# Layer norms by summing additions and ScalarE squares in a two-layer decoder step, with copies, weight loads and a table load moved

## The chip, the cores and the metric

The kernel runs on one core of a Trainium2 chip, as one program. The metric is device time in microseconds (us) of one execution; less is better. Engines are TensorE (PE, its weight loads PEld), VectorE (DVE), ScalarE (ACT), GpSimd (POOL) and SyncE (SP, which here only issues DMAs).

## What is computed

Two layers on 512 prompt tokens and 64 sample tokens of width 1024, all in fp32. Layer 0 mixes tokens by causal pooling and a spatial gate, layer 1 by a recurrence (RWKV-7) and latent attention (paged cache for the samples). Each mixer, and after it each mixture of experts (16 experts of width 256, two for each token), ends in a residual norm, so there are four:

```python
x = layernorm(ALPHA * x + mixer(x), g0, b0)
x = layernorm(ALPHA * x + moe(x),   g1, b1)

def layernorm(x, g, b):            # over the 1024 features of a token
    mu = x.mean(-1)
    var = mean((x - mu) ** 2)
    return (x - mu) * rsqrt(var + 1e-5) * g + b
```

## The kernel before

**Tiles.** The 576 tokens lie in five row tiles: four of 128 prompt tokens and one, number 4, of the 64 sample tokens. A norm works on one row tile at a time, a token in each partition, its 1024 features side by side in `acc`; the result goes to `x`. TensorE then turns the tile (features to the partitions, `turn_x`, L1167 to L1176, line L1174) and ScalarE copies it from PSUM to `xT` (`copy_xT`, L1864, line L1868), from where the next matrix products take it.

**The four norms.** The code numbers them k = 0 to 3 (two for each layer). Each is made of these pieces on VectorE: `row_stats` (L2184: two statistics passes of 512 columns, an aggregation, and L2190, which adds epsilon to the variance), `center` (L2202: subtract the mean, multiply by g), and `affine` (L2217: a reciprocal, L2221, and two half passes, L2224, that multiply by it and add b). Between them ScalarE takes the root (`norm`, L1870, line L1873). The wait for the variance is in front of the root; ScalarE's table of functions must hold Sqrt then, and loads of tables are placed by the compiler.

**After a mixer** (k = 0 and 2). TensorE makes the output products, half of the columns at a time (`half_output`, L1183; `both_halves`, L1194, for the sample tile), VectorE adds them to ALPHA times x (L2233, L2242) and runs the norm; the order of TensorE's work is written out in `FRONT` and `FRONTS` (L228 to L232). For tile 4 nothing is left to do beside its norm. From its turned form come the last router logits (L1208), then routing on VectorE, then the lists by which GpSimd gathers each expert's rows (L1015), and only then the experts begin. In layer 1, tile 0's norm is spread over the last steps of attention (`ATTENTION`, pieces "stats", "scale", "affine").

**The experts.** `own_tokens` (L1254) runs the sixteen on their gathered tokens (L1279 and L1303); a second branch, `every_expert`, serves crowded experts and isn't taken here. A branch is chosen on each engine by If and Else. Weights come in blocks of 1024 KB, all issued by SP: five ring slots (`slot`) and eight spare places serve as one list of thirteen, and a block is loaded when the product that last read its place is done (L992 to L995).

**The join of the layers** (k = 1). Expert outputs go to DRAM (L1913), GpSimd gathers each token's two rows (L1042), VectorE adds them with their gates (L2432, two for each tile), and the norm follows, tile by tile. SP waits until the gathers of two tiles have landed (L996, L997) and only then loads the first blocks of layer 1, among them the two halves of the latent projection's weights (blocks `("oin", 7)` and `("oin", 8)`). TensorE turns each tile and makes its latent rows (L1426), the first half of them before the next tile is turned. ScalarE's order in `odd` is:

```python
norm(1, 0)
for tile in range(NT):
    if tile + 1 < NT:
        norm(1, tile + 1)
    copy_xT(f"xT{tile}", tile)
    if tile > 0:
        latent_rows(tile - 1)
```

Then comes `PREPARE` (L241; products L1454), and the recurrence.

**The end** (k = 3). Tile 0 is summed by VectorE as at the join; for tiles 1 to 4 TensorE sums in PSUM (L1324, L1332) and VectorE takes the statistics from there (`sum_stats`, L2192). SP stores the tiles.

Of the kernel before, what the change touches and what calls it, by code (L numbers as in the profile page):

```python
# [11 lines left out]
P = 128  # L12
# [44 lines left out]
def constant_table():  # L57
# [25 lines left out]
    put("token", i + P * np.arange(NT)[None, :] * 1.0)  # L83
    put("slots", np.tile(np.arange(CAP) + 1.0, (P, 1)))
# [391 lines left out]
def program(nc, A, outs):  # L476

    ctx = ExitStack()
    with ctx:
# [62 lines left out]
        ln_std = sem("ln_std")  # L542
        ln_left = sem("ln_left")
# [196 lines left out]
        gate2 = view(work, o + 4 * NT, NT, 2)  # L740
        gate_matrix = view(x_t, (NT - 1) * D_MODEL, NT - 1, 2, P)
# [181 lines left out]
        def _(sp):  # L923
# [17 lines left out]
            while n < len(BLOCKS):  # L941
# [31 lines left out]
                if key[0] in ("w_gu", "w_down") and n - NSLOT >= FIRST_EXPERT_BLOCK[key[1]]:  # L973
# [11 lines left out]
                    flag = is_crowded(sp, layer)  # L985
                    with sp.If(flag > 0):
                        for m in rest:
                            load(m, BLOCKS[m - NSLOT][1])
                    with sp.Else():
                        for i in range(2):  # L990
                            sp.wait_ge(xg_loaded[layer][i], 16)
                        for j in range(AHEAD[-1] + 1, 3 * N_EXP):  # L992
                            if j >= NSPARSE:
                                take(sp, ejob(layer, (j - NSPARSE) // 3, "D1" if (j - NSPARSE) % 3 == 2 else "GU"))
                            load_spare(layer, j)  # L995
                        for tile in range(2):  # L996
                            sp.wait_ge(gathered[layer][tile], 32)  # L997
                    n = rest.stop
# [862 lines left out]
        def _(act):  # L1861
# [12 lines left out]

            def router_scores(layer, tile):
# [9 lines left out]
            def mixture(layer):  # L1885
                L = f"{layer}."
                for tile in range(NT):
                    if (layer, tile) != (1, 0):
                        norm(2 * layer, tile)
# [10 lines left out]
                with act.If(flag > 0):  # L1900
# [6 lines left out]
                    if layer == LAYERS - 1:  # L1907
                        for tile in range(NT):
                            norm(2 * layer + 1, tile)
                with act.Else():  # L1910
# [46 lines left out]
                    store_rows(N_EXP - 1)  # L1957
                    if layer == LAYERS - 1:
                        for tile in range(NT):
                            norm(2 * layer + 1, tile)  # L1960
# [37 lines left out]
            def odd():  # L1998
                norm(1, 0)
                for tile in range(NT):  # L2000
                    if tile + 1 < NT:
                        norm(1, tile + 1)
                    copy_xT(f"xT{tile}", tile)
# [109 lines left out]
            def attention(name, at):  # L2113
# [54 lines left out]
                elif name == "scale":  # L2168
                    norm(2, at)
# [11 lines left out]
        def _(dve):  # L2181
            step = stepper(dve, dve_step)

            def row_stats(k, tile):  # L2184
                r = ROWS[tile]
                for half in range(2):
                    i = dve.bn_stats(bn6[0:r, tile, half, :], acc[0:r, tile, 512 * half:512 * half + 512])
                step(i)
                step(dve.bn_aggr(mv[0:r, tile, :], bn6[0:r, tile, :, :]))
                dve.tensor_scalar(rstd[0:r, tile:tile + 1], mv[0:r, tile, 1:2], LN_EPS, None, ALU.add).then_inc(ln_var, 1)  # L2190
# [37 lines left out]
            def add_output(layer, half, tile):  # L2228
# [5 lines left out]
                                              ALU.mult, ALU.add), n)  # L2234
# [663 lines left out]
```

## Time and profile before

| | |
|---|---|
| time, median of 3 runs | 1149.94 us (1149.74 to 1151.49) |
| the profiled execution's own time | 1148.0 us |
| its span, first to last instruction | 1145.8 us |
| PE busy | 1031.4 us (90%) |
| PE weight loads | 681.3 us (59%) |
| DVE busy | 520.1 us (45%) |
| ACT busy | 305.3 us (27%) |
| POOL busy | 107.1 us (9%) |
| mean granted clock of TensorE | 0.946 |

Times in the profile are counted from the first instruction. A row of the timeline gives start, duration, engine, line, operation, output and inputs with their shapes, and how often; in brackets how long the engine had been idle before, and who ended that. The chain is the sequence of work, followed back from the last instruction, that set the end. In the trace one product in fp32 counts as two matmul records.

### The profile page before, as it was taken

The numbers are of one execution on the slowest core, as the hardware profiler recorded it, in microseconds if no ns is written. First come the engines' busy times: TensorE is split into PE (matmuls) and PEld (weight loads), VectorE is DVE, ScalarE is ACT, GpSimd is POOL, SyncE is SP. The second block draws the span as 40 slices with busy tenths as digits, with TensorE's granted clock in tenths as the row PEclk, the third lists the DMA queues.
The fourth block names the chain that finished last, engine by engine and source line by source line (L and its number), as shares of the span: only waits on it lengthen the run. The fifth ranks groups of instructions, "written<-read, shape, count | busy, mean of one in ns | idle before, by whom it ended". The sixth has DMA issues, their size and how long they took to land.

```text
span 1145.8 us, 25479 instructions
## 1 busy us (share of the span) xinstructions
PE 1031.4 (90%) x10346; PEld 681.3 (59%) x10346; DVE 520.1 (45%) x1283; ACT 305.3 (27%) x839; POOL 107.1 (9%) x136
## 2 busy tenths in 40 slices
PE   7999996699997499999899999989999958999975
PEld 3687454466664267777788887456555535666632
DVE  1581236222222746497636663766624362222227
ACT  0102003123333123323334333155430023222320
POOL 0010000200000300000211110301000002000021
PEclk9999997699999599999999998999999967999997
DMA  9663206999993831122322242575353079999845
GB/s 347 254 86 83 87 37 240 287 369 368 371 415 114 275 146 42 71 83 75 91 76 71 76 133 75 178 285 204 123 219 147 19 322 306 375 374 373 357 130 182
DMA packets 79981, 225.33 MB, mean 197 GB/s; under 512 B 9312, under 2 KB 50320, under 8 KB 61296
## 3 DMA queue, kind: packets, MB, share of 16 engines
q1 hardware_dynamic: 64304, 153.29, 37.1%
q0 software_dynamic: 11968, 57.71, 15.4%
q10 hardware_dynamic: 3584, 12.58, 3.0%
q8 instruction: 88, 1.44, 0.5%
q14 instruction: 37, 0.30, 0.1%
HBM read 201.57 MB, written 40.86 MB: 212 GB/s over the span
## 4 chain that ended last, share of the span: by engine, by line
PE 84%; DMA 5%; issue 5%; DVE 4%; ACT 1%; POOL 1%; DVEq 0%; POOLq 0%; SPq 0%; ACTq 0%
PE bank L1279 16%; PE bank L1183 10%; PE bank L1454 9%; PE bank L1303 8%; PE bank L1370 5%; PE bank L1551 4%; PE bank L1389 3%; PE bank L1426 2%; PE bank L1261 2%; DMA ring<-in_stream_dram 1%; PE bank L1804 1%; PE bank L1829 1%; PE bank L1194 1%; DMA xkept<-x 1%; PE bank L1531 1%
## 5 line engine op out<-in xcount | busy, mean ns | idle before, releaser
L1183 PE MATMUL bank<-ring,cat 128*128 128x512 f32 x256 | 112.6, 594 | 1.3 <-ACT cat L1972 1.3
L1454 PE MATMUL bank<-xT,ring 128*128 128x288 f32 x448 | 110.9, 407 | 0.0
L1454 PEld LDWEIGHTS bank<-xT,ring 128*128 128x128 f32 x448 | 84.6, 190 | 23.8 <-issue 1.1
L2408 DVE TENSOR_TENSOR work<-work,bank 128x192 f32<-128x192 f32 x32 | 11.3, 354 | 161.9 <-ACT work L1943 161.9
L1279 PE MATMUL bank<-ring,work 128*32 128x128 f32 (+1 forms) x1344 | 81.7, 316 | 1.0 <-DVE work L2404 1.0
L1183 PEld LDWEIGHTS bank<-ring,cat 128*128 128x128 f32 x256 | 47.5, 190 | 57.2 <-issue 57.2
L2415 DVE COPY work<-bank 64x512 f32<-64x512 f32 x64 | 44.0, 688 | 67.2 <-PE bank L1303 66.7
L1279 PEld LDWEIGHTS bank<-ring,work 128*32 128x32 f32 (+1 forms) x1344 | 56.3, 121 | 24.8 <-issue 11.5
L1370 PE MATMUL bank<-xT,ring 128*128 128x288 f32 x256 | 63.1, 407 | 0.0
L1370 PEld LDWEIGHTS bank<-xT,ring 128*128 128x128 f32 x256 | 48.3, 190 | 13.5 <-issue 0.4
L1943 ACT ACTIVATE work<-bank 128x192 f32<-128x192 f32 x32 | 10.6, 331 | 161.0 <-PE bank L1279 161.0
L1954 ACT COPY work<-bank 32x256 f32<-32x256 f32 x128 | 46.4, 363 | 21.0 <-PE bank L1303 19.8
L1015 POOL DMA_INDIRECT work<-xkept,idx x32 | 29.4, 920 | 206.4 <-PE bank L1261 171.6
L1261 PEld LDWEIGHTS bank<-const,work 96*128 96x128 f32 x256 | 24.5, 151 | 35.2 <-issue 21.5
L2233 DVE SCALAR_TENSOR_TENSOR acc<-x,bank 128x512 f32<-128x512 f32 x16 | 11.0, 687 | 74.4 <-PE bank L1183 74.3
L1261 PE MATMUL bank<-const,work 96*128 96x96 f32 x256 | 30.8, 268 | 12.9 <-DMA work<-xkept,idx 12.9
L1873 ACT ACTIVATE stat<-stat 128x1 f32<-128x1 f32 (+1 forms) x20 | 4.1, 203 | 135.6 <-DVE stat L2190 115.7
L1389 PE MATMUL bank<-ring,xT 128*128 128x512 f32 (+1 forms) x96 | 33.1, 544 | 7.7 <-DMA ring<-in_stream_dram 7.7
L1174 PE MATMUL bank<-const,x 128*128 128x128 f32 (+1 forms) x120 | 17.2, 290 | 21.9 <-DVE x L2224 21.9
L1551 PE MATMUL bank<-ring 64*64 64x64 f32 x944 | 34.0, 219 | 1.3 <-DVE ring L2709 1.1
L1303 PE MATMUL bank<-ring,work 128*32 128x256 f32 (+1 forms) x288 | 35.0, 454 | 0.0
L1426 PE MATMUL bank<-ring,xT 128*128 128x416 f32 (+1 forms) x96 | 29.2, 491 | 4.5 <-DMA ring<-in_stream_dram 4.5
(444 smaller groups left out, 1887.8 us busy)
## 6 DMA issues: line engine op xcount, KB each, us to landing
ring<-in_stream_dram SPq DMA_DIRECT2D x63, 1024.0 KB, 9.4
work<-in_stream_dram SPq DMA_DIRECT2D x16, 1024.0 KB, 14.8
cat<-in_stream_dram SPq DMA_DIRECT2D x16, 1024.0 KB, 17.4
by_batch<-in_pages_dram SPq DMA_DIRECT2D x128, 128.0 KB, 2.4
x<-in_stream_dram SPq DMA_DIRECT2D x12, 1024.0 KB, 17.6
xT<-in_stream_dram SPq DMA_DIRECT2D x12, 1024.0 KB, 15.7
yrows<-work ACTq DMA_DIRECT2D x32, 384.0 KB, 7.7
lnp<-in_ln_dram POOLq DMA_DIRECT2D x4, 1024.0 KB, 10.6
```

What stands on the lines that cost most here:

```text
L1015: pool.indirect_dma_start(out=xg[0:CAP, e % NXG, :], out_offset=None, in_=xkept, in_offset=bass.IndirectOffsetOnAxis(ap=idx[0:CAP, e:e + 1 ...
L1183: i = pe.matmul(bank(n)[0:ROWS[tile], :], cat[:, k, tok(tile)], slot(w[k // 4], 4, 512)[:, k % 4, :], start=(k == 0), stop=(k == KC - 1))
L1261: i = pe.transpose(bank(n, 4, CAP)[:, k, :], xg[0:CAP, e % NXG, P * (4 * g + k):P * (4 * g + k + 1)], ident[0:CAP, 0:CAP])
L1279: i = pe.matmul(by_half[rows * q:rows * q + rows, :, to:to + width], xgT[:, e % 2, k, at:at + rows], w[:, :, width * q:width * q + width], ...
L1303: i = pe.matmul(bank(n)[rows * q:rows * q + rows, 0:width], hTS[:, e % 2, k, at:at + rows], w[:, width * q:width * q + width], start=(k == ...
L1370: i = pe.matmul(bank(n)[:, 0:nn], slot(w, KC, 256)[:, k, P * (m % 2):P * (m % 2) + P], xT[:, k, a:a + nn], start=(k == 0), stop=(k == KC - 1))
L1389: i = pe.matmul(bank(n)[to, 0:cols.stop - cols.start], xT[:, k, tok(tile)], slot(w, 4, 512)[:, k % 4, cols], start=(k == 0), stop=(k == KC ...
L1426: i = pe.matmul(bank(n)[to, 0:cols.stop - cols.start], xT[:, k, tok(tile)], slot(w[q], 4, 512)[:, k % 4, cols], start=(k == 0), stop=(k == ...
L1454: i = pe.matmul(bank(n + s)[:, 0:nn], slot(w, KC, 256)[:, k, P * (m % 2):P * (m % 2) + P], xT[:, k, a:a + nn], start=(k == 0), stop=(k == ...
L1551: i = pe.matmul(bank(n, 4, HD)[rc, j, :], d[a][rc, half, j, :], d[b][rc, half, j, :], start=True, stop=True)
L1954: i = act.copy(yS[WIDE:CAP, (e - 1) % NYS, 256 * q:256 * q + 256], bank(n)[THIN * q:THIN * q + THIN, 0:256])
L2415: i = dve.tensor_copy(yS[0:WIDE, (e - 1) % NYS, 512 * q:512 * q + 512], bank(n)[WIDE * q:WIDE * q + WIDE, :])
```

## The change

- The additions that make `acc` also write the sum of each row into the statistics tile (`accum_out`); `row_mean` makes the mean of it with one small operation. The statistics passes stay in `sum_stats` (the end, tiles 1 to 4); in the crowded branch a reduction takes their place.
- On ScalarE `spread` squares `mean - acc` over the 1024 columns with a sum, waits for that, and takes the root of sum/1024 + epsilon. It stands for `norm` everywhere but for tiles 1 to 4 of the end. The squares themselves go to a part of `work` that nothing reads.
- A root of one constant, behind the store of the last expert's rows in both layers.
- In `odd`, ScalarE copies a turned tile ahead of the next tile's `spread`.
- SP loads the two blocks of latent weights behind the experts' weights, each once the product that last read its place is done, ahead of its wait for the gathers.

```diff
+    put("lneps", np.full((P, 1), LN_EPS))
...
+        squares = [work[:, 10368:10368 + D_MODEL], work[:, 0:D_MODEL]]
...
@@ SP @@
+                    ahead = [BLOCK_AT["oin", q] for q in (8, 7)] if layer == 0 else []
                     with sp.If(flag > 0):
-                        for m in rest:
+                        for m in [*rest, *sorted(ahead)]:
                             load(m, BLOCKS[m - NSLOT][1])
                     with sp.Else():
...
                             load_spare(layer, j)
+                        for m in ahead:
+                            j = max(j for j in range(3 * N_EXP) if j % NSPARSE == (m - FIRST_EXPERT_BLOCK[layer]) % NSLOT)
+                            take(sp, ejob(layer, j // 3, "D1" if j % 3 == 2 else "GU"))
+                            load(m, None)
                         for tile in range(2):
                             sp.wait_ge(gathered[layer][tile], 32)
-                    n = rest.stop
+                    n = rest.stop + len(ahead)
@@ ScalarE @@
+            def spread(k, tile):
+                r = ROWS[tile]
+                act.wait_ge(ln_var, NT * k + tile + 1)
+                act.activation(squares[k % 2][0:r, :], acc[0:r, tile, :], ACT.Square, bias=mv[0:r, tile, 0:1], scale=-1.0,
+                               accum_out=mv[0:r, tile, 1:2]).then_inc(ln_spread, 1)
+                act.wait_ge(ln_spread, NT * k + tile + 1)
+                act.activation(rstd[0:r, tile:tile + 1], mv[0:r, tile, 1:2], ACT.Sqrt, bias=c("lneps", r),
+                               scale=1.0 / D_MODEL).then_inc(ln_std, 1)
...
                     if (layer, tile) != (1, 0):
-                        norm(2 * layer, tile)
+                        spread(2 * layer, tile)
...
                     store_rows(N_EXP - 1)
+                    act.activation(nmr[0:1, 0:1], c("lneps", 1), ACT.Sqrt)
                     if layer == LAYERS - 1:
                         for tile in range(NT):
-                            norm(2 * layer + 1, tile)
+                            (spread if tile == 0 else norm)(2 * layer + 1, tile)
...
             def odd():
-                norm(1, 0)
+                spread(1, 0)
                 for tile in range(NT):
+                    copy_xT(f"xT{tile}", tile)
                     if tile + 1 < NT:
-                        norm(1, tile + 1)
-                    copy_xT(f"xT{tile}", tile)
+                        spread(1, tile + 1)
...
                 elif name == "scale":
-                    norm(2, at)
+                    spread(2, at)
@@ VectorE @@
-            def row_stats(k, tile):
+            def row_mean(k, tile, parts):
                 r = ROWS[tile]
-                for half in range(2):
-                    i = dve.bn_stats(bn6[0:r, tile, half, :], acc[0:r, tile, 512 * half:512 * half + 512])
-                step(i)
-                step(dve.bn_aggr(mv[0:r, tile, :], bn6[0:r, tile, :, :]))
-                dve.tensor_scalar(rstd[0:r, tile:tile + 1], mv[0:r, tile, 1:2], LN_EPS, None, ALU.add).then_inc(ln_var, 1)
+                second = bn6[0:r, tile, 1, 0:1] if parts == 2 else None
+                dve.tensor_scalar(mv[0:r, tile, 0:1], bn6[0:r, tile, 0, 0:1], second if parts == 2 else 1.0 / D_MODEL,
+                                  1.0 / D_MODEL if parts == 2 else None, ALU.add if parts == 2 else ALU.mult,
+                                  *((ALU.mult,) if parts == 2 else ())).then_inc(ln_var, 1)
+                dve.wait_ge(ln_var, NT * k + tile + 1)
...
             def add_output(layer, half, tile):
...
-                                              ALU.mult, ALU.add), n)
+                                              ALU.mult, ALU.add, accum_out=bn6[0:r, tile, half, 0:1]), n)
...
             def add_both_halves(layer):
...
-                                                 bank(n)[NS * half:NS * half + NS, :], ALU.mult, ALU.add)
+                                                 bank(n)[NS * half:NS * half + NS, :], ALU.mult, ALU.add,
+                                                 accum_out=bn6[0:NS, tile, half, 0:1])
...
                     def add_row(tile, k):
...
+                        total_of = bn6[0:r, tile, 0, 0:1] if k == 1 else None
                         dve.scalar_tensor_tensor(acc[0:r, tile, :], yg[0:r, tile, k, :], gate2[0:r, tile, k:k + 1],
-                                                 acc[0:r, tile, :], ALU.mult, ALU.add).then_inc(combined, 1)
+                                                 acc[0:r, tile, :], ALU.mult, ALU.add, accum_out=total_of).then_inc(combined, 1)
...
                     for tile in range(NT):
                         if layer < LAYERS - 1 or tile == 0:
                             add_row(tile, 0)
                             add_row(tile, 1)
-                            row_stats(2 * layer + 1, tile)
+                            row_mean(2 * layer + 1, tile, 1)
                             center(2 * layer + 1, tile)
```

## Rows read from the trace of the kernel before

**Rows 1.** Timeline, tail of layer 0's mixer stage, tile 4.

```profile
183.67 1.38 DVE L2242 SCALAR_TENSOR_TENSOR acc<-x,bank 64x512 f32<-64x512 f32 x2 [3.16 <-PE bank L1194]
...
185.09 1.28 DVE L2187 BATCH_NORM_STATS2 stat<-acc 64x6 f32<-64x512 f32 x2
...
186.63 0.14 DVE L2190 TENSOR_SCALAR stat<-stat 64x1 f32<-64x1 f32 x1
186.71 1.26 DVE L2205 SCALAR_TENSOR_TENSOR x<-acc,stat,lnp 64x1024 f32<-64x1024 f32 x1
186.81 0.20 ACT L1873 ACTIVATE stat<-stat 64x1 f32<-64x1 f32 x1 [1.49 <-DVE stat L2190]
...
188.20 1.41 DVE L2224 SCALAR_TENSOR_TENSOR x<-x,stat,lnp 64x512 f32<-64x512 f32 x2
...
189.00 1.35 PE L1174 MATMUL bank<-const,x 64*128 64x64 f32 x8 [1.65 <-DVE x L2224]
```

**Rows 2.** Timeline, tail of layer 1's mixer stage: the same turn of tile 4.

```profile
926.42 1.35 PE L1174 MATMUL bank<-const,x 64*128 64x64 f32 x8 [1.65 <-DVE x L2224]
```

**Rows 3.** Timeline, the join of the layers, tile 0.

```profile
378.02 2.60 DVE L2432 SCALAR_TENSOR_TENSOR acc<-work,acc 128x1024 f32<-128x1024 f32 x2 [10.49 <-DMA work<-yrows,rowi]
...
383.81 1.41 DVE L2224 SCALAR_TENSOR_TENSOR x<-x,stat,lnp 128x512 f32<-128x512 f32 x2
...
384.61 1.97 PE L1174 MATMUL bank<-const,x 128*128 128x128 f32 x8 [18.58 <-DVE x L2224]
...
389.75 1.07 ACT L1868 COPY xT<-bank 128x512 f32<-128x512 f32 x2
```

**Rows 4.** Chain of waits (start, us, what), the join and the stage behind it.

```profile
381.38 9.65 DMA ring<-in_stream_dram
...
391.07 5.92 PE bank L1426 x8
...
397.99 5.59 PE bank L1426 x16
...
404.45 5.59 PE bank L1426 x16
...
423.10 23.48 PE bank L1454 x96
```

**Rows 5.** Busy time by stretch: length, PE, PEld, DVE, ACT, POOL, granted clock, DMA share, GB/s.

```profile
391.00:397.00 6.00, 5.92 (x10) 2.97 (x11) 5.86 (x9) 0.20 (x1) 0.00 (x0) 0.50 0.97 313
```

**Rows 6.** Timeline, the end: statistics of the second half of tile 1.

```profile
1124.94 0.70 DVE L2197 BATCH_NORM_STATS2 stat<-bank 128x6 f32<-128x512 f32 x1 [2.10 <-PE bank L1332]
```

**Rows 7.** Groups by line (busy us, mean ns): VectorE's reads of an accumulator.

```profile
L2596 DVE DVE_READ_ACCUMULATOR2_ANT stat<- 128x1 f32 (+1 forms) x10 | 0.8, 80 | 0.0
```

**Rows 8.** Groups by line, ScalarE: a copy of 1024 columns, reads of an accumulator.

```profile
L1898 ACT ACTIVATE acc<-x 128x1024 f32<-128x1024 f32 (+1 forms) x10 | 9.7, 1043 | 0.0
...
L2142 ACT ACTIVATION_READ_ACCUMULATOR ring<-bank,stat 128x1 f32 x32 | 6.6, 206 | 0.0
```

**Rows 9.** Groups by line and shape, the recurrence: root with a bias, its table loads.

```profile
L2107 ACT ACTIVATE xT<-bank,stat 128x512 f32<-128x512 f32 x4 | 2.7, 687 | 6.0 <-PE bank L1658 6.0
L2107 ACT ACT_TABLE_LOAD x1 | 1.3, 1283 | 0.0
```

**Rows 10.** Timeline, layer 0's first tile: TensorE's output products, VectorE's last pass.

```profile
113.54 20.84 PE L1183 MATMUL bank<-ring,cat 128*128 128x512 f32 x48 [1.33 <-ACT cat L1972]
...
131.49 1.42 DVE L2224 SCALAR_TENSOR_TENSOR x<-x,stat,lnp 128x512 f32<-128x512 f32 x2
```

**Rows 11.** Timeline, layer 1's tile 0: centering.

```profile
873.81 1.28 DVE L2205 SCALAR_TENSOR_TENSOR x<-acc,stat,lnp 128x1024 f32<-128x1024 f32 x1 [9.50 <-DMA lnp<-in_ln_dram]
```

**Rows 12.** Busy time by stretch (columns as in rows 5): the last expert of layer 0.

```profile
353.00:356.00 3.00, 3.00 (x26) 1.73 (x26) 1.38 (x2) 0.73 (x4) 0.00 (x0) 1.00 0.03 11
```

**Rows 13.** Timeline, ScalarE: a table load and the activation behind it.

```profile
439.44 1.28 ACT L2028 ACT_TABLE_LOAD   x1
440.74 0.68 ACT L2028 ACTIVATE work<-work 64x576 f32<-64x576 f32 x1
```

More of the change, by code:

```diff
@@ L542, in program @@
         ln_std = sem("ln_std")
+        ln_spread = sem("ln_spread")
         ln_left = sem("ln_left")
@@ L1908, in mixture @@
                         for tile in range(NT):
-                            norm(2 * layer + 1, tile)
+                            spread(2 * layer + 1, tile)
                 with act.Else():
@@ L1957, in mixture @@
                     store_rows(N_EXP - 1)
+                    act.activation(nmr[0:1, 0:1], c("lneps", 1), ACT.Sqrt)
                     if layer == LAYERS - 1:
                         for tile in range(NT):
-                            norm(2 * layer + 1, tile)
+                            (spread if tile == 0 else norm)(2 * layer + 1, tile)
             def gate(m):
@@ L2258, in norm_output @@
                         landed(dve, job(f"{layer}.{'op'[half]}{tile}"), 1)
-                row_stats(k, tile)
+                row_mean(k, tile, 2)
                 center(k, tile)
@@ L2393, in mixture @@
                     for tile in range(NT):
-                        row_stats(2 * layer + 1, tile)
+                        r = ROWS[tile]
+                        for half in range(2):
+                            step(dve.tensor_reduce(bn6[0:r, tile, half, 0:1], acc[0:r, tile, 512 * half:512 * half + 512], AX.X,
+                                                   ALU.add))
+                        row_mean(2 * layer + 1, tile, 2)
                         center(2 * layer + 1, tile)
@@ L2439, in mixture @@
                             add_row(tile, 1)
-                            row_stats(2 * layer + 1, tile)
+                            row_mean(2 * layer + 1, tile, 1)
                             center(2 * layer + 1, tile)
@@ L2445, in mixture @@
                         affine(2 * layer + 1, tile)
-                assert step.count[0] == steps_after
+                    dve.sem_inc(dve_step, steps_after - step.count[0])
+                step.count[0] = steps_after
             dve.memset(aP[:, :, 0:16], 0.0)
@@ L2865, in attention @@
                         landed(dve, job(f"1.{'op'[half]}{at}"), 1)
-                    row_stats(2, at)
+                    row_mean(2, at, 2)
                 elif name == "scale":
```

## The prediction, made before the changed kernel was run

> **What bounds the kernel now.** I read the chain of waits first: of a span of 1145.8 us TensorE holds nearly all, so work taken from another engine pays only where TensorE sits idle behind it. Norms touch the chain at four places, and each was then read in the timeline.
>
> At the tail of each mixer stage everything that routes tokens hangs on the last row tile (64 sample rows). In layer 0 VectorE adds the output from 183.67, runs its two statistics passes at 185.09, aggregates, adds epsilon at 186.63, centers at 186.71 and reaches the last pass at 188.20; TensorE, idle, turns the tile at 189.00 [rows 1]. Layer 1 repeats this 737.42 us later: 926.42 [rows 2]. The other tiles of these stages are hidden behind TensorE.
>
> Between the layers TensorE is idle from 366 on. Gathered rows reach VectorE at 378.02, its last pass over tile 0 starts at 383.81, and the turn at 384.61 [rows 3]. Then two things are late. ScalarE copies the turned tile only at 389.75, since the root of tile 1 stands ahead of the copy in its queue. And the latent weights, issued at 381.38 once the gathers of two tiles have landed, take 9.65 us, so the latent rows start at 391.07 [rows 4]. Their first eight records take 5.92 us, to 396.99, at a granted clock of 0.50, the 1.2 GHz level [rows 5]; the sixteen from 397.99 on take 5.59, less than half as much each. From there TensorE needs 6.46 us for each tile (397.99 to 404.45: 0.87 for the turn, 5.59 for the latents), and it waits for nothing up to 423.10 and behind it [rows 4].
>
> At the end of the kernel tile 0 is followed by tile 1, whose second half VectorE waited 2.10 us for, until TensorE had summed it at 1124.94 [rows 6].
>
> **The change, part by part.**
>
> 1. *Statistics.* Gone from VectorE, per tile, are the two passes (1.28), the aggregation and the epsilon (0.14): 1.62 us from 185.09 to 186.71 [rows 1]. New there are a read of the sum behind each summing add (0.08, the mean of such reads [rows 7]) and one small operation of 0.14, like the epsilon one. New on ScalarE is a square over 1024 columns. The copy over 1024 columns takes 1.04, and the read of an accumulator 0.21 [rows 8], which I count as 0.1 because it begins before the activation ends. The root is 0.20 [rows 1]. For the two hand-overs (the read's to the root, VectorE's to ScalarE) and for the two biases that now come from a tensor I take 0.25: a root with such a bias took 0.69 over 512 columns [rows 9], where half of 1.04 is 0.52. Together 1.6 us from mean to root, beside a centering of 1.26 on VectorE.
>
>  *Tails of the mixer stages.* Adds end at 185.05, plus 0.16 for two reads; mean ready 185.35; root 186.95; reciprocal; last pass at 187.2 instead of 188.20: **1.0 us**, twice: **2.0**. Ends: 1.4 each if VectorE's own centering is the later one, 0.5 if hand-overs cost 0.25 each. Sigmoid's table load, 1.28 behind the root, then ends about as late as the copy of the turned tile becomes possible, so it stays just hidden.
>
>  *Hidden tiles.* In the first tile of layer 0 Square runs with Gelu's table set and the root needs a load in between, on its path; a load in front of a waiting root used to be hidden. Its 1.28 against a gain of 1.0 moves the last pass from 131.49 to 131.8, and a half is done 0.7 later; TensorE is busy with output products until 134.38 [rows 10]: nothing lost. Layer 1's tile 0 waits for its norm parameters until 873.81 [rows 11], after any such load. All other tiles come 1.0 earlier for nothing. What covers them is TensorE's work; without it each would be worth what the tails are.
>
> 2. *The join of the layers.* The load added early is issued in the branch taken, in the wait where the automatic one stood already. But past the meeting of the branches the program can't know which set is loaded: one leaves Silu's, the other the root's. So I count a load for the first Square, hidden in ScalarE's idle time, and **a second between this Square and its root**, as the five roots of the recurrence needed one, after Exp [rows 9]. Tile 0 then: adds end 380.62, mean 380.85, Square read out 382.1, load to 383.4, root 383.7, last pass 383.95: 0.14 later than now. Turn 384.75 to 386.7. The copies now come first in ScalarE's queue, so the latent rows follow at 386.7, if the weights are there. They are: both loads (1024 KB each) move behind the last load of expert weights and wait only for expert 14's first product, some 350 us into the span; DMA is at 0.03 soon after [rows 12], and even 10 us would end before 366. SP's queue behind them holds only the wait for gathers, and then one load of 9.65 or less in place of three; it is due after 415.
>
>  Eight records at the low clock take 5.92: 392.6 instead of 396.99, **4.4 us**. A record takes 0.74 at the low and 0.35 at the high clock, so a rise before the last three is worth 1.2 more, and one that comes two records late, with 0.4 of longer hand-overs, 1.2 less. Taken: **4.6**. VectorE stays ahead after that: 2.60 for the two adds, 0.28, 1.6, and 1.7 for reciprocal and last pass make 6.2 us a tile against TensorE's 6.46. Tile 1 is ready at about 391, tile 4 at 410, and the recurrent constants (issued behind tile 4) land as much earlier. After 423 TensorE has no wait, so the gain carries.
>
>  *A rule against this.* After a load of 1.28 the next activation starts at once: 439.44 and 1.28, then 440.74 [rows 13]. The Trainium skill (ScalarE: Activation LUTs, What ACT_TABLE_LOAD costs) adds a drain of about 1.38 us to each switch. By it the join would give 3.2 instead of 4.6; this trace disagrees.
>
> 3. *The end.* Tile 0 finishes about 1 us earlier, and tile 1 waits for TensorE as before [rows 6]: **0**. Its loss of cover is the 2.10 us wait.
>
> Sum: 2.0 + 4.6 = **6.6 us**. The profiled execution took 1148.0, so 1141.4; the median of the runs shown, 1149.94, lies 1.9 above it, so 1143.3 as a median. A measurement here can tell about 0.2% (2.3 us) from no change.
>
> **Rivals.**
>
> A. *No second load at the join.* For it: I infer the load from the code, and no row shows how a meeting of branches is handled. Tile 0 is 1.28 earlier, latents from 385.4: gain 4.6 + 1.3 = 5.9 there. 2.0 + 5.9: **1142.0**.
>
> B. *Adds that sum, with both inputs in SBUF, run at half rate.* Now they take 1.28 for 1024 columns, as fast per column as those that read a bank (0.68 for 512) [rows 1, 3]. With 1.28 more, VectorE needs 7.5 us a tile and, no longer TensorE, paces the join: tile 4's last pass at 415.3, its turn at 416.1, against 416.5 now (404.45 and two periods, less a turn of 0.87). Join 0.4, tails 2.0: **1147.5**. The Trainium skill says that two SBUF inputs wider than bf16 halve such an instruction, leaving no port for reading the accumulator back (Vector Engine (DVE) Microarchitecture Reference, Points that are easy to get wrong). The adds above have two such inputs and show no halving; none of them sums, so it stays open.
>
> C. *The join gives nothing* (weights land no earlier, or a DMA further on holds the start). Against it: idle DMA at 353, no DMA behind 391 in the chain. 2.0 remain: **1147.9**.
>
> D. *Slower: every summing add doubles and its read costs 0.28.* At the tails this is 1.38 + 0.4 against 1.0: 0.8 lost, twice. At the join 7.7 us a tile puts tile 4's turn at 416.95: 0.4 lost. **1152.0**. It decides from about 0.5 us more for each 512-column add in the tails. Against it: the reads seen are 0.08.
>
> **How the numbers follow.** Forecast 0.62, A 0.20, B 0.06, C 0.07, D 0.05. The range: A with an early clock and full tails (4.4 + 1.3 + 1.2 + 2.8 = 9.7) gives 1140.2; the forecast's low ends (3.2 + 1.0) give 1145.7, and I reach on to B's 1147.5. Faster by over 0.2% is the forecast and A, less their edges, and a part of B: 0.84. C, most of B and half of D are within 0.2%: 0.12. Slower 0.04.
>
> **What would show it.** No statistics passes over acc but for the last four tiles. A load between the first Square and its root at the join; the copy of its turned tile under 1 us behind the turn; latent rows starting at 386 to 387 without a DMA wait, TensorE's next stage at about 418.5. Last passes of the tails 1.0 earlier against the end of the output product. Summing adds still at 0.69 and 1.28. Wrong: adds of 2.5 us, VectorE as the releaser of turns 2 to 4, a gap behind 423, or latent rows that still wait for weights.

## The result, and the profile after

The changed kernel took 1139.14 us (median of 5, 1136.55 to 1141.32) against 1149.74 for the kernel before in the same session (median of 5, 1147.09 to 1151.49): ratio 0.9908, 95% interval 0.9879 to 0.9937, which is 7.2 to 13.9 us less. A second measurement, of the same code, gave 1139.89 (6 runs) against 1148.54 (29 runs): 0.9928, interval 0.9905 to 0.9952. Ratios here and below are the measured ones, with their interval; they differ by up to 0.0024 from the quotient of the two medians. The prediction was 1143.3 with a range of 1140.2 to 1147.5. The direction was right; the gain was larger than the range allowed.

Profiled execution against profiled execution: 1140.39 against 1148.0, spans 1138.2 against 1145.8, so 7.6 us less. The lines of the code move by 8 up to the latents and by more behind them: the turns of tiles are L1182, the output products L1191 and L1202, the latents L1434, the C products behind the join L1462, the summing products at the end L1340.

The tail of layer 0, tile 4, in the timeline of the kernel after (it answers to [rows 1]; the tile starts 0.79 later in this execution because the first stage ran that much longer):

```profile
184.46 0.68 DVE L2260 SCALAR_TENSOR_TENSOR acc<-x,bank 64x512 f32<-64x512 f32 x1 [4.17 <-PE bank L1202]
185.07 0.07 DVE L2260 DVE_READ_ACCUMULATOR acc<-x,bank 64x1 f32 x1
...
185.90 0.21 DVE L2205 TENSOR_SCALAR stat<-stat 64x1 f32<-64x1 f32 x1
186.14 1.15 ACT L1886 ACTIVATE work<-acc,stat 64x1024 f32<-64x1024 f32 x1
186.14 1.28 DVE L2223 SCALAR_TENSOR_TENSOR x<-acc,stat,lnp 64x1024 f32<-64x1024 f32 x1
...
187.41 0.29 ACT L1889 ACTIVATE stat<-stat,const 64x1 f32<-64x1 f32 x1
187.72 1.28 ACT L1895 ACT_TABLE_LOAD   x1
...
188.00 1.41 DVE L2242 SCALAR_TENSOR_TENSOR x<-x,stat,lnp 64x512 f32<-64x512 f32 x2
```

The two statistics passes are gone, a summing add takes 0.68 as one that did not sum, and its read 0.07. From the first add to the last pass it is 3.54 us (184.46 to 188.00) where it was 4.53 (183.67 to 188.20): 0.99 less, the 1.0 predicted, with the engines in the order that the prediction gave.

The chain of waits behind it:

```profile
189.70 7.59 DMA xkept<-x
...
197.33 8.95 issue
...
206.51 4.86 DMA work<-xkept,idx
...
211.41 1.56 PE bank L1269 x8
212.97 3.51 issue
216.49 0.57 DVE work L2427
...
217.29 7.38 PE bank L1287 x96
```

The chain leads back to the store of the normed rows, but that had landed at 197.3, 9 us ahead of the first gather. What the gather waited for is the list, as the timeline says for the kernel after and, second, for the kernel before:

```profile
206.51 0.97 POOL L1023 DMA_INDIRECT work<-xkept,idx  x1 [16.27 <-DVE idx L2358]
206.94 0.97 POOL L1015 DMA_INDIRECT work<-xkept,idx  x1 [16.50 <-DVE idx L2339]
```

Counted from the first output product (114.33 and 113.54), the gather goes out 1.2 us sooner: the 1.0 of the norm, and 0.2 more, as TensorE's turn of tile 4 now ends at 189.9, ahead of the clock's fall at 190.3 (before, the clock fell at 188.9 and the turn began at 189.0; in e10 below, whose clock fell at 187.9, the list gains 1.0). Its rows are turned 0.7 sooner (211.41 and 211.37): the transfer took longer. VectorE's first copy behind the branch comes after 3.51 us of issue, and the first expert's products start 0.2 sooner (217.29 and 216.71). From there to the turn of that expert's hidden values, before and after (length, PE, PEld, DVE, ACT, POOL, granted clock, DMA share, GB/s):

```profile
216.71:224.53 7.82, 7.79 (x106) 5.24 (x105) 0.91 (x2) 1.91 (x3) 0.91 (x1) 0.81 1.03 306
217.29:225.52 8.23, 8.19 (x104) 5.74 (x105) 0.57 (x2) 0.66 (x2) 0.00 (x0) 0.77 1.01 320
```

TensorE's work is the same: length times granted clock, unrounded, is 6.36 in both. What differs is how much of it lies ahead of the clock's rise.

The join, tile 0, in the timeline (it answers to [rows 3]):

```profile
379.10 2.60 DVE L2456 SCALAR_TENSOR_TENSOR acc<-work,acc 128x1024 f32<-128x1024 f32 x2 [10.57 <-DMA work<-yrows,rowi]
...
381.63 0.08 DVE L2456 DVE_READ_ACCUMULATOR acc<-work,acc 128x1 f32 x1
...
381.93 1.15 ACT L1886 ACTIVATE work<-acc,stat 128x1024 f32<-128x1024 f32 x1 [10.19 <-DVE stat L2205]
...
382.98 0.19 ACT L1886 ACTIVATION_READ_ACCUMULATOR work<-acc,stat 128x1 f32 x1
383.19 1.28 ACT L1889 ACT_TABLE_LOAD   x1
...
384.48 0.29 ACT L1889 ACTIVATE stat<-stat,const 128x1 f32<-128x1 f32 x1
...
385.89 1.97 PE L1182 MATMUL bank<-const,x 128*128 128x128 f32 x8 [18.87 <-DVE x L2242]
...
387.04 0.59 ACT L1876 COPY xT<-bank 128x512 f32<-128x512 f32 x1 [2.27 <-PE bank L1182]
...
387.73 1.72 PE L1434 MATMUL bank<-ring,xT 128*128 128x416 f32 x2
```

The second table load is where it was foretold, between the first square and its root, and ScalarE's copy is no longer behind a root. The chain of waits of the same stretch (it answers to [rows 4]):

```profile
387.86 4.87 PE bank L1434 x8
392.73 0.87 PE bank L1182 x8
393.60 5.59 PE bank L1434 x16
...
412.75 5.96 PE bank L1434 x40
418.71 5.53 PE bank L1462 x22
```

No transfer of weights is on it. The first eight records take 4.87 instead of 5.92, because the granted clock rises sooner behind their start (columns as in rows 5):

```profile
390.00:391.00 1.00, 1.00 (x3) 0.61 (x2) 0.62 (x2) 0.78 (x3) 0.00 (x0) 0.50 0.93 258
391.00:392.00 1.00, 1.00 (x3) 0.47 (x2) 0.96 (x3) 0.00 (x0) 0.00 (x0) 0.65 0.89 176
392.00:393.00 1.00, 1.00 (x8) 0.63 (x6) 1.00 (x2) 0.00 (x0) 0.00 (x0) 1.00 0.33 78
```

The end, in the chain of waits of the kernel after:

```profile
1106.31 5.42 DMA work<-yrows,rowi
1111.77 5.47 PE bank L1340 x8
1117.26 0.71 DVE stat L2215
```

and in that of the kernel before:

```profile
1118.32 6.59 PE bank L1332 x8
1124.94 0.71 DVE stat L2197
```

The same eight products take 1.12 us less, and nothing about them was changed. They run at both levels of the clock, and it rises sooner behind their start; the experiments show with which part of the change that goes.

### The profile page after: what moved, and what is told of

It is laid out like the page before. It is cut to its first block, busy times and chain, and to the rows that moved or that the text cites. A ratio compares the mean times of both kernels' runs of the same rounds, so it can differ in the third digit from the quotient of the medians.

```text
span 1138.2 us, 25510 instructions
## 1 busy us (share of the span) xinstructions
PE 1029.1 (90%) x10346; PEld 679.6 (60%) x10346; DVE 498.4 (44%) x1261; ACT 329.6 (29%) x875; POOL 107.3 (9%) x136
## 4 chain that ended last, share of the span: by engine, by line
PE 85%; issue 5%; DMA 4%; DVE 4%; ACT 1%; POOL 0%; DVEq 0%; POOLq 0%; SPq 0%; ACTq 0%
PE bank L1287 16%; PE bank L1191 10%; PE bank L1462 9%; PE bank L1311 8%; PE bank L1378 5%; PE bank L1559 4%; PE bank L1397 3%; PE bank L1434 2%; PE bank L1269 2%; DMA xkept<-x 1%; PE bank L1812 1%; PE bank L1837 1%; PE bank L1202 1%; PE bank L1539 1%; PE bank L1771 1%
## 5 line engine op out<-in xcount | busy, mean ns | idle before, releaser
L1191 PE MATMUL bank<-ring,cat 128*128 128x512 f32 x256 | 112.6, 594 | 1.3 <-ACT cat L1990 1.3
L1462 PE MATMUL bank<-xT,ring 128*128 128x288 f32 x448 | 110.9, 407 | 0.0
L1462 PEld LDWEIGHTS bank<-xT,ring 128*128 128x128 f32 x448 | 84.6, 190 | 23.8 <-issue 1.1
L1191 PEld LDWEIGHTS bank<-ring,cat 128*128 128x128 f32 x256 | 47.5, 190 | 57.2 <-issue 57.2
L1287 PEld LDWEIGHTS bank<-ring,work 128*32 128x32 f32 (+1 forms) x1344 | 57.0, 121 | 26.9 <-issue 13.9
L1960 ACT ACTIVATE work<-bank 128x192 f32<-128x192 f32 x32 | 10.6, 331 | 163.8 <-PE bank L1287 163.8
L1886 ACT ACTIVATE work<-acc,stat 128x1024 f32<-128x1024 f32 (+1 forms) x16 | 18.4, 1150 | 83.7 <-DVE stat L2205 83.5
L1559 PE MATMUL bank<-ring 64*64 64x64 f32 x944 | 34.1, 219 | 1.3 <-DVE ring L2734 1.1
L1182 PE MATMUL bank<-const,x 128*128 128x128 f32 (+1 forms) x120 | 16.1, 276 | 20.6 <-DVE x L2242 20.6
L1876 ACT COPY xT<-bank 128x512 f32<-128x512 f32 (+1 forms) x30 | 15.1, 546 | 64.2 <-PE bank L1182 64.2
```

What stands on the lines that cost most here:

```text
L1191: i = pe.matmul(bank(n)[0:ROWS[tile], :], cat[:, k, tok(tile)], slot(w[k // 4], 4, 512)[:, k % 4, :], start=(k == 0), stop=(k == KC - 1))
L1287: i = pe.matmul(by_half[rows * q:rows * q + rows, :, to:to + width], xgT[:, e % 2, k, at:at + rows], w[:, :, width * q:width * q + width], ...
L1462: i = pe.matmul(bank(n + s)[:, 0:nn], slot(w, KC, 256)[:, k, P * (m % 2):P * (m % 2) + P], xT[:, k, a:a + nn], start=(k == 0), stop=(k == ...
L1559: i = pe.matmul(bank(n, 4, HD)[rc, j, :], d[a][rc, half, j, :], d[b][rc, half, j, :], start=True, stop=True)
```

## The experiments

Twelve experiments ran, three of them repeats of a kernel. For each, its own trace was cut at the same places of TensorE's work, because the time of a whole run scatters by some 10 us (the kernel before: 1142.73 to 1152.62 in 25 runs). The cuts: the first output product of layer 0; the turn of the first expert's hidden values in each layer (L1288, at 224.53 in the kernel before); the turn of the last expert's in layer 0 (361.94, called the last expert's turn below); the first C product behind the join; the first output product of layer 1; the first summing product of the end (1103.02 in the kernel before); the span's end. This table is worked out from the starts in the timelines, in us. (The ratios of e1 to e4 are against 1148.54 in 29 runs, those of e5 to e8 against 1148.42 in 25.)

```
kernel (profiled execution)   start   tail 0  join   middle  tail 1   end    span
before                        113.54  110.99  61.09  421.01  117.55  42.78  1145.8
before, once more (e1)        113.64  110.99  61.29  420.57  117.76  42.90  1146.0
ahead only (e11)              114.10  111.24  59.42  423.12  117.75  42.54  1147.0
copies first only (e12)       113.36  110.93  59.23  422.54  117.66  42.83  1145.4
both, old statistics (e3)     113.96  111.10  58.22  424.18  117.55  42.76  1146.6
new statistics only (e4)      113.95  110.53  62.15  420.68  117.33  41.22  1144.7
the same again (e8)           114.09  110.70  60.00  419.21  117.34  41.22  1141.4
new at the tails only (e5)    114.30  110.52  59.71  430.44  116.84  41.35  1152.0
new at tail 0 only (e10)      114.77  111.32  62.09  424.24  117.54  42.80  1151.6
new at tail 1 only (e9)       114.85  111.31  61.48  420.32  117.29  41.62  1145.7
all but the tails (e6)        113.56  111.07  55.63  419.57  117.70  42.73  1139.1
after                         114.33  111.19  55.71  419.67  117.42  41.04  1138.2
after, once more (e2)         114.24  110.72  55.20  420.59  117.24  41.46  1138.3
after, root early (e7)        114.64  110.72  54.10  419.01  117.22  41.17  1135.7
```

The two stretches of experts behind the tails, which the table leaves out, took 137.40 to 137.41 and 141.43 to 141.44 in all fourteen.

**e1 and e2: the two kernels themselves, once more.** Not a line is changed.

> The kernel before against itself, to show how far two medians of one kernel stand apart. Each theory expects a ratio of 1; if single executions differ by some 4 us, as the five of before and of after did, the medians of five may differ by 1 to 2 us, and that alone would account for a part of the 10.6 us between the medians of before and after.

> The changed kernel once more. Theory S (the mechanism is as predicted and worth 6.6 to 8 us, the rest of the 10.6 us is scatter of the medians): 6 to 9 us faster. Theory M (a gain of some 3 us more that the prediction has no term for): 10 to 11 us faster again.

Measured: e1 1148.64 (12 runs), ratio 1.0002 (0.9983 to 1.0021); e2 1139.89, ratio 0.9928. The stages of each pair agree to 0.6 us, except the middle (recurrence and attention) in which they differ by up to 1. A third pair, e4 and e8, stands further apart: 2.1 at the join, 1.5 in the middle. So the gain is real, and some 8 us.

**e3: join only.** The old statistics, with the weights ahead and the copies first:

```diff
-                        for m in rest:
+                        for m in [*rest, *sorted(ahead)]:
...
                 for tile in range(NT):
+                    copy_xT(f"xT{tile}", tile)
                     if tile + 1 < NT:
                         norm(1, tile + 1)
-                    copy_xT(f"xT{tile}", tile)
```

> Only the latent weights ahead of the gathers and the copies ahead of the roots; the statistics stay as before. Latent rows should start near 386.6 in the time of the trace before (now 391.07). After that VectorE needs 7.1 us a tile against TensorE's 6.46 and becomes the later one: tile 4 is turned at about 413.0 instead of 416.5. So 3.5 us faster. Rival: TensorE stays the pace, 4.4 us or more.

Measured: 1147.50, ratio 0.9988 (0.9966 to 1.0009): 1.4 us, where 3.5 was expected; the interval, up to 3.9 us, doesn't exclude it. In the trace the join is 2.9 us shorter, and it says what became of the rest. The latents start 24.67 us behind the last expert's turn, in the kernel before 29.13 (391.07 less 361.94): 4.5 us won. But from there to the C products it takes 33.55 instead of 31.96. The chain of waits of e3 is VectorE's, tile after tile:

```profile
387.13 1.30 DVE acc L2437
...
388.45 1.30 DVE stat L2192 x2
389.77 0.22 DVE stat L2194
...
391.60 1.42 DVE x L2229 x2
...
394.25 1.30 DVE acc L2437
```

One tile takes VectorE 7.1 us with the old statistics (387.13 to 394.25), more than the 6.46 that TensorE needs. In the kernel before this was hidden because TensorE started so late. With the earlier start VectorE is the next thing late, and 1.6 of the 4.5 us go back: it costs 2.6, and the clock's rise, 4.1 us behind the first latents instead of 6.0, returns 1.0.

**e4 and e8: new statistics only.** The kernel after without the loads ahead and with the old order of copies; e8 is the same kernel again.

```diff
-                    ahead = [BLOCK_AT["oin", q] for q in (8, 7)] if layer == 0 else []
+                    ahead = []
...
-                    copy_xT(f"xT{tile}", tile)
                     if tile + 1 < NT:
                         spread(1, tile + 1)
+                    copy_xT(f"xT{tile}", tile)
```

> Statistics by sums and squares and the early root load, without the moved weights and copies. The join should give nothing, since the copy (near 391) and the weights (391.07) still hold the latent rows; the two tails should give 1.0 each: 2.0 us faster. Rival: the experts behind each tail start no earlier, because VectorE's first instruction of the branch comes 5.6 to 7.2 us after its last one ahead of it, whatever the others did: 0 to 1 us.

> The stats-only kernel a second time, because its profiled execution lay 3.6 us above the median of its runs. If its 5.3 us are real: again 4 to 6.5 us less by the runs. If they were scatter: 2 us less, as its stages add up to in the first profile (tails 0.5 and 0.6, join -0.5, end 1.6). In the profile the C products start as late as before or later (the weights land behind them), whichever holds.

Measured: 1143.20, ratio 0.9954 (0.9935 to 0.9974), and 1143.75, ratio 0.9970 (0.9949 to 0.9990). A gain of 3.0 to 5.9 us lies in both intervals. Against the kernel before, the stages give: tail 0 0.5 and 0.3 less, tail 1 0.2 and 0.2 less, join 1.1 more and 1.1 less, end 1.6 less in both, middle 0.3 and 1.8 less. So 1.2 us outside the middle in e4 and 3.2 in e8. The tails' 0.7 in e4 lies in the rival's 0 to 1 us, but not for its reason: VectorE's first copy and the first expert's products do come sooner (at tail 0 1.1 and 1.3 us). The latents start 30.44 and 29.62 behind the last expert's turn, no sooner than before (29.13), so the statistics alone bring no earlier start at the join; the surprise is the end. How much of the medians' gain the join's clock and the middle hold, two executions don't show.

**e5: new statistics at the tails only; e6: everywhere but at the tails.** One guard in each of three functions:

```diff
             def spread(k, tile):
+                if k not in (0, 2):
+                    norm(k, tile)
+                    act.sem_inc(ln_spread, 1)
+                    return
...
             def row_mean(k, tile, parts):
+                if k not in (0, 2):
+                    return row_stats(k, tile)
```

e5 also has neither the loads ahead nor the copies first; in e6 the guard reads (1, 3), and both are kept.

> The kernel before with the new statistics at the two layer tails only; join, end, loads and the order of copies stay as before. The prediction's step for the tails: 1.0 us at each, both on the path, total 2.0 us less. Rival T (the gathers wait for the transfers, not for the norm): the turn of tile 4 comes 1.0 us sooner after the start of the output products, but the first expert product at most 0.5 us sooner, because the gathered rows landed at 211.37, 211.41, 211.41, 211.49 and 211.54 in five executions with either kind of statistics; total 0 to 1.0 us less. Third possibility (the statistics are what carried the 5.3 us of the stats-only kernel): 3 us or more.

> The whole change except at the two tails, which keep the old statistics: new ones at the join and for tile 0 of the end, weights ahead, copies first. If the join and the end carry the gain: the C products start 5.0 to 6.5 us sooner after the start of the output products than before, the end is 1.2 to 1.6 us shorter, total 6 to 8 us less. If the tails carry the part that the stats-only kernel had over its reckoning: 3 to 4 us less. By the prediction's own terms: 4.6 us less.

Measured: e5 1146.33, ratio 0.9985 (0.9966 to 1.0003); e6 1141.30, ratio 0.9946 (0.9927 to 0.9966). At tail 0 in e5 the routing products start 1.28 us sooner behind the first output product (84.66 instead of 85.94), the first gathered rows are turned 0.97 sooner, the first expert's products start 1.69 sooner (101.48 instead of 103.17), and the turn of its hidden values 0.47. Rival T had the products at most 0.5 sooner, held by the gathers; that is refuted. They run longer at the low clock: 9.04 us to the turn instead of 7.82. In the profiled execution, the slowest of the twelve, the middle took 430.4. e6 keeps the whole gain of the join, 5.5 us. The expectation failed for the end: e6, with the new statistics there, takes 42.73 as before, and e5, with the old ones there, 41.35. The end's gain belongs to the tails. e6's chain has the eight products at their old length:

```profile
1105.52 5.89 DMA work<-yrows,rowi
1111.46 6.70 PE bank L1340 x8
1118.18 0.71 DVE stat L2229
```

**e9 and e10: new statistics at one tail.** The same guard with (2,) and with (0,).

> New statistics at the tail of layer 1 alone. Theory P (the end's 1.6 us come from where the layer 1 tail sets the fall of the granted clock, not from the end's own statistics): the stretch at the end from the first summing product to the end of the span takes 41.0 to 41.5 us, with some 6.8 us at the lower clock level instead of 10.1. Rival Q (the end is shorter by something of the layer 0 tail, or by chance): 42.7 to 42.9 us. The tail itself: router result 1.15 us sooner, first expert's turns 0.2 to 0.5 us sooner.

> New statistics at the tail of layer 0 alone. Theory P: the end takes 42.7 to 42.9 us as before; theory Q: 41.0 to 41.5. At the layer 0 tail the router result comes 1.2 us sooner, the first expert's turns 0.3 to 0.5 us sooner (the gathered rows land where they landed, and the first expert runs longer at the lower clock level).

Measured (one execution each): the end takes 41.62 with tail 1 new, just outside theory P's 41.0 to 41.5 and far from Q's 42.7, and 42.80 with tail 0 new. So P's order of cause holds. Its second number doesn't: in e9 the low stretch is not 6.8 us but 10.2, only it begins sooner. What goes with the time is the rise. It comes 3.0 to 3.6 us behind the start of the eight products in the seven kernels with a new tail 1 (after, e2, e4, e5, e7, e8, e9) and 5.7 to 6.2 behind it in the seven others, and the end takes 41.04 to 41.62 in the one set and 42.54 to 42.90 in the other. The rows at the rise, of e6:

```profile
1111.00:1117.00 6.00, 5.54 (x7) 2.45 (x8) 3.72 (x6) 1.54 (x3) 3.01 (x3) 0.50 1.03 367
1117.00:1118.00 1.00, 1.00 (x3) 0.29 (x3) 0.00 (x0) 0.00 (x0) 0.00 (x0) 0.75 0.98 209
```

and of the kernel after, whose products started at 1111.77:

```profile
1110.00:1115.00 5.00, 3.23 (x4) 1.51 (x5) 4.47 (x8) 1.54 (x3) 4.04 (x4) 0.50 0.98 333
1115.00:1116.00 1.00, 1.00 (x3) 0.38 (x2) 0.66 (x2) 0.00 (x0) 0.32 (x1) 0.84 1.03 422
```

At tail 0, e10 shows no gain at the first expert's hidden values (111.32), though its list of rows came 1.0 us sooner and the expert's products 0.5; there the low stretch lasted from 187.9 to 222.1, 34 us, where the kernel before has 31 (188.9 to 219.6).

**e11 and e12: the loads ahead alone, the copies first alone.** Each is one of the two edits of e3.

> The kernel before with the two latent weight blocks asked for ahead of the gathers and nothing else. The latents then wait for the copies of the turned tile behind its square root alone: the copies ended at 390.8 and the weights landed at 391.03 before, so at most 0.3 us at the start of the latents and 61.0 us from the last expert's turns to the C products (61.1 and 61.3 before). If the weights cost more than that (they landed later in the stats-only kernels), 58.2 us as with both parts, and the order of copies is worth nothing.

> The kernel before with the copies of a turned tile ahead of the next tile's root and nothing else. The latents then wait for their weights, which land about 391: 61.0 us from the last expert's turns to the C products, as before. If the weights come later, as in the stats-only kernels, 60 to 62 us; if the copies were what held, 58.2.

Measured (one execution each): latents 28.74 and 28.65 behind the last expert's turn, against 29.13 and 29.41 in the two of the kernel before, and 24.67 with both. Each alone is worth 0.4 to 0.8 at the start, both 4.5 to 4.7. They hide each other, as the prediction's reading of [rows 3, 4] had it. The C products came 1.7 to 2.1 sooner, more than expected; in both executions the clock rose 2.9 to 3.4 behind the first latents instead of 6, and other kernels with a late start show both cases (e8 2.9, e4 5.6).

**e7: the root's table once more, early.** The kernel after, and:

```diff
             def odd():
+                act.activation(nmr[0:1, 1:2], c("lneps", 1), ACT.Sqrt)
                 spread(1, 0)
```

> The kernel after with one more root of one element at the start of ScalarE's part behind the branch, so that the root table is there before VectorE's first sum. If the table load of 383.19 stood on tile 0's path: no load between the first square and its root, tile 0's turn 1.3 us sooner, and the time 1.3 us below the kernel after (9.6 below before, if that is 8.3). If the granted clock rises on its own step all the same, less than 0.5 us; if the earlier start moves the rise too, 2 us or more.

Measured: 1137.87 (7 runs), ratio 0.9932 (0.9908 to 0.9955). The timeline of the join:

```profile
381.81 1.15 ACT L1886 ACTIVATE work<-acc,stat 128x1024 f32<-128x1024 f32 x1 [10.01 <-DVE stat L2206]
...
382.86 0.19 ACT L1886 ACTIVATION_READ_ACCUMULATOR work<-acc,stat 128x1 f32 x1
383.08 0.29 ACT L1889 ACTIVATE stat<-stat,const 128x1 f32<-128x1 f32 x1
...
384.49 1.97 PE L1182 MATMUL bank<-const,x 128*128 128x128 f32 x8 [17.63 <-DVE x L2243]
```

The load is gone from between square and root. The turn comes 21.72 us behind the last expert's, against 22.96 and 22.81 in the kernel after: 1.1 to 1.2 sooner; the C products 1.1 to 1.6 sooner. So the load stood on the path, at nearly its own length. The whole run's time can't tell e7 from the kernel after; its median is the lowest of all.

## Why the prediction was right or wrong

**Tails: right at the norm, wrong at the price.** The norm came 1.0 us sooner as worked out, engine by engine, and the hidden tiles cost nothing: the first tile's last pass came 0.26 later behind the first output product (0.3 foretold), and tile 4's adds start 70.13 (tail 0) and 77.05 (tail 1) behind that product in all fourteen executions. The step that failed is "1.0 us, twice: 2.0". It carried the gain on to the experts whole, with no term for the low clock at which they begin. How much sooner each thing comes behind the first output product, as means of the seven kernels with the new tail against the seven with the old:

```
                                     tail 0   tail 1
first gather goes out                1.23     1.18
its rows are turned                  0.55    -0.11
VectorE's first copy                 0.75     0.96
first expert's products start        1.03     0.96
the clock rises                     -0.49    -0.17
turn of its hidden values            0.28     0.41
```

The gathers took longer when they went out sooner; why is left open, and it was not what decided: what came last ahead of the products was VectorE's copy, or (tail 0 of before, e11 and e12) the turned rows of the second expert. The last step is the clock's. From the first expert's products to that turn, length times granted clock is 6.34 to 6.36 us at both tails in all fourteen. Ahead of the rise, at a granted clock of 0.50, a us does half the work, so products 1.0 sooner give 0.5, and a rise 0.5 or 0.2 later takes back 0.25 or 0.1. Term 2.0, measured 0.7.

**Join: right in mechanism, too small.** Foretold were a second load, tile 0 no sooner, the copy within 1 us behind the turn, latents at 386 to 387, C products at 418.5: measured load at 383.19, turn 22.96 us behind the last expert's instead of 22.67 (0.3 later where 0.14 stood; e1 and e2, 22.86 and 22.82, show none), copy 1.15 behind the turn's start, latents 387.73, C products 418.71, in a span that ran 1.0 late at that point. Latents started 4.3 to 4.8 us sooner behind the last expert, where the sum had 4.4. What was mis-sized is the clock behind their start, taken at 0.2 us and priced at 1.2 at most: from latents to C products 30.91 and 30.55 instead of 31.96 and 31.88. That, too, is the clock alone: this length less half of the time from the first latents to the rise is 28.9 in both executions of before and in after. In e2 it is 29.9: the clock rose 1.3 behind the start, and then the second tile's norm, ended by VectorE, held its turn until 391.21, so a part of the early rise was lost. In all 5.4 to 6.1 where 4.6 stood.

**End: the step that failed, "0".** Tile 0's earlier finish was worth nothing, as argued (e6). But the end ran 1.46 us shorter on average (41.30 against 42.76), in exactly the kernels that changed the tail of layer 1. The prediction took TensorE's products there as a fixed duration; they run partly at the low clock, and it rose 3.0 to 3.6 us behind their start instead of 5.7 to 6.2. That this goes with tail 1 is shown by fourteen executions. The way there is shown in part. From the clock's rise in tail 1 to its rise at the end it is 167.25 us in the seven kernels with the old tail 1 (956.90 to 1124.15 in the kernel before) and 163.84 in the seven with the new (951.49 to 1115.34 in the kernel after). From the same first rise to the first summing product it is 146.0 to 146.4 in the one set and 145.2 to 145.8 in the other: the experts, begun sooner, have done more when the clock rises. So the work moved by some 0.5 us against the clock's rises, and the next rise moved by 3.4 at once. What makes the clock step so is left open.

**The sum.** By stages 0.7 + 5.7 + 1.5 = 7.9 us, against 7.6 between the two profiled spans (the first stage was 0.8 longer, the middle 1.3 shorter). Predicted 6.6. Both measured intervals hold 7.9. For the 10.6 between the first session's medians no stage shows a further cause: the second measurement gave 8.3 by its ratio. As a difference the predicted range ran from 2.4 to 9.7 us less, so that the first median fell outside is in part scatter, and the error of the sum is 1.3 us, made of one term too large by 1.3 and two too small by 2.6. The middle stage, which no part of the change touches on the path, took 419.0 to 430.4 us in fourteen executions, with 13.7 to 41.0 us at the lower clock level in it (e5 has both maxima). Four kernels with an early join had 419.0 to 420.6, but e3, early too, 424.2, and e8, with a late one, 419.2; the kernel before had 420.6 and 421.0. Whether an early join shortens it is left open.

**The rivals.** A (no second load) is refuted by the row at 383.19; e7 shows that it would have been worth 1.1 to 1.6 at the join. B and D (summing adds slower) are refuted: two such adds over 1024 columns with both inputs in SBUF took 2.60 as before, the read 0.08. The Trainium skill (Vector Engine (DVE) Microarchitecture Reference, Points that are easy to get wrong) would have them halved with no port left for the read; this trace disagrees. C (the join gives nothing) is refuted by the latents. The rule of the drain behind a table load (the Trainium skill, ScalarE: Activation LUTs, What ACT_TABLE_LOAD costs) is not borne out either: the load at 383.19 took 1.28, the root began at 384.48, and taking the load away gained 1.1 to 1.2, not 2.7.

**The range** was too narrow on the fast side. It had the clock's 1.2 at the join only together with rival A, and no clock term at the tails or at the end. All three terms that were mis-sized are restarts of TensorE at the low clock.

## What to carry to other kernels

Follow an earlier result over every transfer and engine behind it to work that counts, and ask at which clock that work begins: here 1.2 us at the list were 1.0 at the experts' products and 0.3 to 0.4 behind the clock's rise. Don't take a transfer for the cause because the chain goes through it: look when it landed. Two waits that end together have to be moved together, and the engine behind them must be fast enough for the new start: loads ahead and copies first were worth 0.4 to 0.8 us each, 4.5 as a pair, and lasted only with the shorter statistics. Where TensorE restarts after idle time, price the records at the low clock as a term with two values, at every restart on the path.

## What the runs showed of the hardware

The stretches at TensorE's lower clock level took only few lengths, read from rows of half a microsecond: at the tails 30.7 us in 27 of 28 cases and 34.1 in one (e10), at the join 27.3 us in five executions, 23.9 in four, 20.5 in three (e3, e6, after) and 17.1 in two (e2, e7), at the end 6.8 in six and 10.2 in eight. Equal starts didn't make equal rises: e3 and e2 start their latents equally far behind the last expert (24.67 and 24.65), and their clock rose 4.1 and 1.3 us later.

VectorE's first instruction behind the branch into the experts started 1.1 to 3.5 us after the first gathered rows had been turned (1.1 in e5 and 1.3 in e9, both in layer 1; 3.5 in the kernel after in layer 0), with nothing in the profile that it waited for.
